# SSD scan of a decoder trunk: y formed in feature rows, two heads in the two column halves of the array

### Which function is being tuned?

```python
def step(s, inp):                                   # one chunk; s: the carried state
    xc, dtc, bc, cc = inp
    cum = jnp.cumsum(dtc * a, axis=1)
    seg = cum[:, :, None] - cum[:, None, :]
    decay = jnp.exp(jnp.where(causal[None, :, :, None, None], seg, -jnp.inf))
    cb = jnp.einsum('btgn,bsgn->btsg', cc, bc)
    w = cb[..., None] * decay * dtc[:, None]
    y = jnp.einsum('btsgh,bsghp->btghp', w, xc)
    y = y + jnp.einsum('btgn,bghpn->btghp', cc, s) * jnp.exp(cum)[..., None]
    to_end = jnp.exp(cum[:, -1:] - cum) * dtc
    s = jnp.exp(cum[:, -1])[..., None, None] * s + jnp.einsum('bsgh,bsghp,bsgn->bghpn', to_end, xc, bc)
    return s, y
```

### What does the change do?

For prompt chunks y is formed in feature rows at once. For each pair of heads, the x of a head (64 columns) is the loaded operand and the head's weights (128 columns) are streamed; the first head of a pair writes partitions 0 to 63 and the second 64 to 127 of one bank. The carried state is then multiplied in the same way, into the same place: the state of a head is loaded, and C times exp(cum) of that head is streamed. For that ScalarE forms exp(cum) of all heads (`carried`) and VectorE multiplies it with C (`weigh_c`), one chunk ahead. y_back and the two steps of `combine` on y are left out for prompt chunks; the sample chunk goes as before. y alternates between two banks. One of the two buffers of exp(cum) C lies where the first sample state is loaded, so that this load is issued after the seventh chunk.

```diff
--- before.py
+++ after.py
@@ -224,6 +224,7 @@
         (cr0, cr1, s0t), _ = region(T0, "ssd", [("cr0", [P, HG, P], F32), ("cr1", [P, HG, P], F32), ("s0t", [P, DB, P], F32)])
         cumrow = [cr0, cr1]
         s0 = [s00, s01]
+        cdec = [at("cdec0", [P, HG, P], off=scan0), at("cdec1", [P, HG, P], off=T0 + 8192)]
 
 
         qkv = [[at(f"qkv{gr}{k}", [P, SEQ], off=X1 + (3 * gr + k) * SEQ * 4) for k in range(3)] for gr in range(NG)]
@@ -426,8 +427,9 @@
         COPIES = (((2, 0, 256),), ((2, 256, 256),), ((2, 512, 256),), ((2, 768, 240), (2, 1008, 8)),
                   ((1, 0, 256),), ((1, 256, 240), (1, 496, 8)), ((0, 0, 112), (0, 112, 8)))
         assert all(sum(n for part in COPIES for g, _, n in part if g == gr) == ROWS[gr] - DS for gr in range(NG))
-        DSTEPS = [2] + [4] * 7 + [2]
+        DSTEPS = [1] + [2] * 8
         DSUM = sum(DSTEPS)
+        EL, WD = 2 * NT - 1, NCH + NT - 1
 
         def chunk(c):
             return (c * P, P) if c < NT else (SEQ, NS)
@@ -1043,8 +1045,16 @@
                     act.copy(xtok[0:n, :], A[0][0:n, :]).then_inc(a_copied, 1)
                     act.copy(bcb[0:n, 0:P + n], A[1][0:n, 0:P + n]).then_inc(a_copied, 1)
 
+                def carried(c):
+                    act.wait_ge(cr_in[c % 2], g * (80 if c % 2 == 0 else 64) + 16 * (c // 2 + 1))
+                    if c >= 2:
+                        act.wait_ge(b_ready, g * NT + c - 1)
+                    act.activation(cdec[c % 2][:, :, :], cumrow[c % 2][:, :, :], ACT.Exp).then_inc(el_done, 1)
+
                 def decay(c):
                     o, n = chunk(c)
+                    if 1 <= c < NT:
+                        carried(c)
                     act.wait_ge(seg_done, g * NCH + c + 1)
                     for h in range(HG):
                         ins = act.activation(dec[c % 2][0:n, h, 0:n], dec[c % 2][0:n, h, 0:n], ACT.Exp, bias=tokg[0:n, c, 0, h:h + 1], scale=1.0)
@@ -1054,7 +1064,7 @@
                             act.wait_ge(d_step, g * DSUM + sum(DSTEPS[:c - 1]))
                         act.activation(elg[:, c % 2, :], cumrow[c % 2][:, :, P - 1], ACT.Exp).then_inc(el_done, 1)
                     if c + 2 < NCH:
-                        act.wait_ge(el_done, g * NT + c + 1)
+                        act.wait_ge(el_done, g * EL + 2 * c + 1)
                         load_cumrow(c + 2)
 
                 def load_s0(hp):
@@ -1092,7 +1102,6 @@
                 act.dma_start(nc_scr[ds(g * 4, 4), :, :].rearrange("a p n -> p a n"), ncg[:, 2:6, :]).then_inc(nc_out, 16)
 
                 act.wait_ge(conv_done, g * 6 + 6)
-                load_s0(0)
                 load_s0(1)
                 for k in range(3):
                     z_part(k)
@@ -1104,6 +1113,8 @@
                     z_part(3 + c)
                     if c + 1 < NCH:
                         copy_in(c + 1)
+                    if c == NT - 2:
+                        load_s0(0)
                     if c + 2 < NCH:
                         decay(c + 2)
 
@@ -1580,6 +1591,12 @@
                     dve.tensor_tensor(dec[c % 2][0:n, :, 0:n], dec[c % 2][0:n, :, 0:n],
                                       bcb[0:n, P:P + n].unsqueeze(1).to_broadcast([n, HG, n]), ALU.mult).then_inc(w_done, 1)
 
+                def weigh_c(c):
+
+                    dve.wait_ge(el_done, g * EL + 2 * c)
+                    dve.tensor_tensor(cdec[c % 2][:, :, :], cdec[c % 2][:, :, :],
+                                      bc[:, 1, c * P:(c + 1) * P].unsqueeze(1).to_broadcast([P, HG, P]), ALU.mult).then_inc(w_done, 1)
+
                 def heads(a):
                     return a.rearrange("p (h e) -> p h e", e=64)
 
@@ -1587,31 +1604,33 @@
 
                     o, n = chunk(c)
                     b = g * DSUM + sum(DSTEPS[:c])
-                    if c < NT:
-                        dve.wait_ge(b_ready, g * NT + c + 1)
+                    if c == NT:
+                        dve.tensor_tensor(heads(ytok[0:n, :]), heads(A[3][0:n, :]),
+                                          tokg[0:n, c, 3, :].unsqueeze(2).to_broadcast([n, HG, 64]), ALU.mult).then_inc(d_step, 1)
+                        dve.wait_ge(d_step, b + 1)
+                        dve.tensor_tensor(ytok[0:n, :], ytok[0:n, :], A[2][0:n, :], ALU.add).then_inc(d_step, 1)
+                        return
+                    dve.wait_ge(b_ready, g * NT + c + 1)
                     if c == 0:
-                        dve.tensor_copy(ytok[:, :], A[2][:, :]).then_inc(d_step, 1)
                         dve.tensor_copy(st[:, :], A[4][:, :]).then_inc(d_step, 1)
                         return
-                    dve.tensor_tensor(heads(ytok[0:n, :]), heads(A[3][0:n, :]),
-                                      tokg[0:n, c, 3, :].unsqueeze(2).to_broadcast([n, HG, 64]), ALU.mult).then_inc(d_step, 1)
-                    if c < NT:
-                        dve.wait_ge(el_done, g * NT + c + 1)
-                        dve.tensor_tensor(heads(st[:, :]), heads(st[:, :]),
-                                          elg[:, c % 2, :].unsqueeze(2).to_broadcast([P, HG, 64]), ALU.mult).then_inc(d_step, 1)
+                    dve.wait_ge(el_done, g * EL + 2 * c + 1)
+                    dve.tensor_tensor(heads(st[:, :]), heads(st[:, :]),
+                                      elg[:, c % 2, :].unsqueeze(2).to_broadcast([P, HG, 64]), ALU.mult).then_inc(d_step, 1)
                     dve.wait_ge(d_step, b + 1)
-                    dve.tensor_tensor(ytok[0:n, :], ytok[0:n, :], A[2][0:n, :], ALU.add).then_inc(d_step, 1)
-                    if c < NT:
-                        dve.wait_ge(d_step, b + 3)
-                        dve.tensor_tensor(st[:, :], st[:, :], A[4][:, :], ALU.add).then_inc(d_step, 1)
+                    dve.tensor_tensor(st[:, :], st[:, :], A[4][:, :], ALU.add).then_inc(d_step, 1)
 
                 def add_skip(c):
 
                     o, n = chunk(c)
-                    dve.wait_ge(y_ready, g * NCH + c + 1)
+                    if c == NT:
+                        dve.wait_ge(y_ready, g + 1)
+                    else:
+                        dve.wait_ge(b_ready, g * NT + c + 1)
+                    y = A[0] if c == NT else A[2 + c % 2]
                     for m in range(XT):
                         ins = dve.scalar_tensor_tensor(out=xs[:, m, o:o + n], in0=xs[:, m, o:o + n],
-                                                       scalar=ecd[:, m, DB:DB + 1], in1=A[0][:, m * n:(m + 1) * n],
+                                                       scalar=ecd[:, m, DB:DB + 1], in1=y[:, m * n:(m + 1) * n],
                                                        op0=ALU.mult, op1=ALU.add)
                     ins.then_inc(yev_done, 1)
 
@@ -1619,6 +1638,8 @@
                 seg(1)
                 weigh(0)
                 for c in range(NT):
+                    if c + 1 < NT:
+                        weigh_c(c + 1)
                     combine(c)
                     weigh(c + 1)
                     if c + 2 < NCH:
@@ -2256,8 +2277,6 @@
                     o, n = chunk(c)
                     if c == 0:
                         pe.wait_ge(conv_done, g * 6 + 6)
-                    if c >= 2:
-                        pe.wait_ge(yev_done, g * NCH + c - 1)
                     if c == NT:
                         alone(pe)
                     for m in range(XT):
@@ -2269,29 +2288,33 @@
                 def scan(c):
 
                     o, n = chunk(c)
-                    pe.wait_ge(w_done, g * NCH + c + 1)
+                    pe.wait_ge(w_done, g * WD + (WD if c == NT else 2 * c + 1))
                     pe.wait_ge(xe_done, g * NCH + c + 1)
+                    if c >= 2:
+                        pe.wait_ge(yev_done, g * NCH + c - 1)
                     if c == NT:
                         alone(pe)
-                    for h in range(HG):
-                        pe.matmul(A[2][0:n, h * 64:h * 64 + 64], dec[c % 2][0:n, h, 0:n], xtok[0:n, h * 64:h * 64 + 64],
-                                  start=True, stop=True)
-                    if c == NT:
+                        for h in range(HG):
+                            pe.matmul(A[2][0:n, h * 64:h * 64 + 64], dec[c % 2][0:n, h, 0:n], xtok[0:n, h * 64:h * 64 + 64],
+                                      start=True, stop=True)
                         return
                     if c:
                         pe.wait_ge(d_step, g * DSUM + sum(DSTEPS[:c]))
-                        pe.matmul(A[3][:, :], bc[:, 1, o:o + n], st[:, :], start=True, stop=True)
+                    for m in range(XT):
+                        y = [A[2 + c % 2][64 * s:64 * s + 64, m * P:(m + 1) * P] for s in range(2)]
+                        for s in range(2):
+                            h = 2 * m + s
+                            pe.matmul(y[s], xtok[:, h * 64:h * 64 + 64], dec[c % 2][:, h, :], start=True, stop=c == 0)
+                        for s in range(2 if c else 0):
+                            h = 2 * m + s
```

(19 more changed lines are left out.)

### What does the profiler show before the change?

How to read it: one execution, slowest core, us unless ns; L and a number is a source line. 1 busy time by engine, 2 the same in 40 slices (tenths; PEclk the granted TensorE clock), 3 DMA queues, 4 the chain that set the end, 5 groups by cost and what they waited for, 6 DMA issues and landing times.

```text
span 3004.3 us, 45822 instructions
## 1 busy us (share of the span) xinstructions
PE 2873.7 (96%) x17461; PEld 2678.3 (89%) x17461; DVE 1380.9 (46%) x2423; ACT 800.2 (27%) x1948; POOL 803.6 (27%) x546
## 2 busy tenths in 40 slices
PE   7999999999999999999999996779999999999997
PEld 5989998899999889999999983339999999999997
DVE  5475556545664655112232325767743333333334
ACT  4443144224412531232323232212420000000004
POOL 2332233232323232321212101024032322232322
PEclk9999999999999999999999997989999999999998
DMA  5535334334424453021313138794011111111111
GB/s 177 170 96 172 100 115 138 116 116 133 156 74 140 117 163 104 27 62 43 87 50 87 50 105 229 223 297 150 22 43 43 43 50 43 43 43 43 50 47 65
DMA packets 334133, 302.99 MB, mean 101 GB/s; under 512 B 26320, under 2 KB 302336, under 8 KB 332328
## 3 DMA queue, kind: packets, MB, share of 16 engines
q1 hardware_dynamic: 249464, 243.09, 26.4%
q10 hardware_dynamic: 84456, 56.93, 6.3%
HBM read 250.81 MB, written 102.91 MB: 118 GB/s over the span
## 4 chain that ended last, share of the span: by engine, by line
PE 89%; DVE 3%; DMA 3%; issue 2%; ACT 1%; POOL 1%; ACTq 0%; SPq 0%; DVEq 0%; POOLq 0%
PE ps L2132 24%; PE ps L2134 23%; PE ps L2133 23%; PE ps L2277 2%; PE ps L2415 2%; PE ps L2394 2%; PE ps L2335 1%; PE ps L2332 1%; PE ps L2406 1%; PE ps L2499 1%; PE ps L2284 1%; PE ps L2283 1%; PE ps L2483 1%; PE ps L2540 1%; DMA wraw<-in_w_out_dram 1%
## 5 line engine op out<-in xcount | busy, mean ns | idle before, releaser
L2132 PE MATMUL ps<-hH,wH 128*128 128x368 f32 (+1 forms) x2208 | 741.2, 336 | 7.1 <-issue 2.5
L2134 PE MATMUL ps<-hH,wL 128*128 128x368 f32 (+1 forms) x2208 | 723.5, 328 | 0.0
L2133 PE MATMUL ps<-hL,wH 128*128 128x368 f32 (+1 forms) x2208 | 723.3, 328 | 0.0
L764 POOL CAST wH<-wraw 128x1024 fp32r<-128x1024 f32 (+1 forms) x178 | 199.5, 1121 | 1594.9 <-PE ps L2134 1267.4
L2132 PEld LDWEIGHTS ps<-hH,wH 128*128 128x128 f32 x2208 | 416.4, 189 | 32.4 <-issue 25.4
L766 POOL TENSOR_TENSOR wL<-wraw,wH 128x1024 fp32r<-128x1024 f32 (+1 forms) x178 | 440.8, 2476 | 14.3
L2133 PEld LDWEIGHTS ps<-hL,wH 128*128 128x128 f32 x2208 | 416.6, 189 | 0.5
L2134 PEld LDWEIGHTS ps<-hH,wL 128*128 128x128 f32 x2208 | 415.8, 188 | 0.0
L2132 PE MATMUL ps<-mH,wH 128*128 128x368 f32 (+1 forms) x1128 | 371.2, 329 | 2.9 <-issue 2.9
L2133 PE MATMUL ps<-mL,wH 128*128 128x368 f32 (+1 forms) x1128 | 369.8, 328 | 0.0
L2134 PE MATMUL ps<-mH,wL 128*128 128x368 f32 (+1 forms) x1128 | 369.6, 328 | 0.0
(11 more groups left out here) (394 smaller groups left out, 4595.1 us busy)
## 6 DMA issues: line engine op xcount, KB each, us to landing
wraw<-in_w_in_dram SPq DMA_DIRECT2D x92, 512.0 KB, 4.1
wraw<-in_w_up_dram SPq DMA_DIRECT2D x44, 512.0 KB, 3.8
ssdcr<-cum_scr ACTq DMA_DIRECT2D x32, 512.0 KB, 5.2
out_dram<-in_cache_kv_w_dram SPq DMA_DIRECT2D x16, 960.0 KB, 5.4
smkraw<-in_cache_kv_w_dram SPq DMA_DIRECT2D x45, 256.0 KB, 6.7
wraw<-in_w_down_dram SPq DMA_DIRECT2D x22, 512.0 KB, 3.6
smkraw<-in_cache_kv_w_dram SPq DMA_DIRECT2D x9, 1024.0 KB, 6.3
smvraw<-in_cache_kv_w_dram SPq DMA_DIRECT2D x35, 256.0 KB
```

The lines of the kernel that those rows point to most:

```text
L764: pool.tensor_copy(hi, a).then_inc(w_hi, 1)
L2132: pe.matmul(dst, hi, cols(mH[:, k, :], c), start=k == 0, stop=False)
L2133: pe.matmul(dst, hi, cols(mL[:, k, :], c), start=False, stop=False)
L2134: last = pe.matmul(dst, lo, cols(mH[:, k, :], c), start=False, stop=k == kt - 1)
```

### What were the times without the change?

| | |
|---|---|
| median of 3 runs | 3005.64 us (3004.57 to 3009.42) |
| profiled execution: time, span | 3006.18 us, 3004.3 us |
| TensorE matmul busy | 2873.7 us (96%) |
| TensorE weight loads busy | 2678.3 us (89%) |
| VectorE busy | 1380.9 us (46%) |
| ScalarE busy | 800.2 us (27%) |
| GpSimd busy | 803.6 us (27%) |
| granted TensorE clock, mean | 0.981 of full speed |

### What happened to the run time?

The kernel now needs 1.2% less time.

The changed kernel takes 2973.06 us (median of four runs, 2969.95 to 2973.42), the kernel before 3006.6 us beside it. The ratio is 0.9881 with a 95% interval of 0.9867 to 0.9896 (the quotient of the two medians is 0.9888): 1.2% faster, on the forecast of 2973 us and well inside its range.

A forecast was written before the change was run, and what follows sets the result against it. The prediction took TensorE's stream to bound the scan: 95 us removed less 62 us added gives 33 us less, so 2973 us, range 2957 to 3002 us.

The forecast's parts named there:

- TensorE's stream sets the time: Scan chunks: TensorE's matmuls run without a gap, other engines finish beneath them; the change is worth what it takes from TensorE's stream.
- What was removed: Scan on TensorE: transposes of y, heads' 16 passes and state times C leave, 3.08 us in seven chunks, 95 us in all.
- What was added: Scan on TensorE: 960 passes of 64 loaded and 128 streamed columns, taken at 65 ns each, 62 us.
- column halves behave like row halves: New scan passes: column halves overlap as the attention's row halves do, and half the columns load in half the time, some 54 ns.
- The allowance for shape changes: New scan passes on TensorE: 65 ns taken instead of some 54 ns a pass, for changes of the array's shape.
- The other side: New scan passes: column halves run one after the other, 960 at 107 ns cost 103 us, about 3014 us; slower 0.12.
- VectorE barely fits: Scan chunks: VectorE's load stays about 6.9 us while the chunk shrinks from 8.7 to about 7.6 us; should still fit.

### Why was the prediction right?

**Main cause.** The kernel became faster by 33.5 us (3006.6 to 2973.06 us, ratio 0.9881) because the products that form y run on both column halves of TensorE's array at the same time: an fp32 pass of 128 streamed columns then costs 55 ns of TensorE's stream, against 109 ns when neighbours use the same half. With the same passes put in the order first all of one half, then all of the other, the kernel took 3016.14 us beside 3010.14 us for the kernel before (ratio 1.0014, 1.0003 to 1.0026): the gain was gone entirely. A pass on one half does not stream faster by itself: in the kernel before, passes of 64 loaded and 512 streamed columns start 0.43 us apart, as full-width passes do.

**TensorE's stream sets the time.** The forecast said that in the scan only what leaves or enters TensorE's stream counts. It held in both directions. The span fell by 32.8 us and TensorE's busy time by 33.3 us. Four transposes per chunk put back, 32 times 0.44 us or 14 us by the rows, cost 16 us. Taking 30 us of work from VectorE, by leaving out most of the multiplication by C, gained nothing that the times show (2974.14 us, ratio 0.9893 against 0.9881).

**What was removed.** 3.08 us a chunk, 95 us in all, was read from distances between starts: four transposes 0.44 us, the heads' 16 passes 1.73 us, C times the state 0.91 us. The trace after has none of these for prompt chunks.

**What was added.** The forecast took 62 us for 960 passes: 54 ns each if the halves overlap, raised to 65 ns for changes of the array's shape. Measured, the 32 passes of a chunk take 1.75 us (55 ns each) and the borders 0.34 us, together 2.09 us or 65 ns a pass. With the shorter first chunks that makes 63 us, and the sum by the rows 95 - 63 = 32 us, of which the waits for VectorE took 1.2 us. The 54 ns came from a comparison in the trace: in the attention, products on alternating row halves advanced by 107 ns where the stream alone would have needed 215 ns, and a load of half the columns was taken at half the time. That column halves behave like row halves stood in no row of the kernel before; the mechanism was assumed, and it held. The allowance for shape changes was a guess, and that it came out at the measured size is luck. That the price belongs to the change between full and half width was shown by making one more such change in each chunk, which cost 12 us by the times (2985.78 us, ratio 0.9920) and 0.31 us a chunk or 10 us in the timeline, for an expected 11 us.

The Trainium skill, page "TensorEngine Tiling (Array Packing)", section Tiling Modes, says that tiles operate independently, and that changing the tiling mode drains the engine. The traces agree with the first, 55 against 109 ns a pass. The 0.34 us a chunk at the borders fit the second, though no run measures the emptying alone.

**The other side.** Had the halves run one after the other, the forecast gave 3014 us. The run with the halves in turn came to a ratio of 1.0014, 4 us above the kernel before or 3011 us on the scale of 3006.6 us. That it is so near is luck as well: the 3014 us held nothing for the borders (0.34 us a chunk, 11 us), and the run still overlaps where one half ends and the other begins (eight passes in 0.49 us instead of 0.87 us), which takes off 12 us.

**VectorE barely fits.** The operations on VectorE in a chunk of the changed kernel add up to 7.0 us (1.23, 2.07, 1.11, 1.21, 0.69 and 0.69 us) in some 7.7 us, close to the 6.9 us of the forecast (which adds single durations that overlap; by busy time the rows before give about 6.5 us). TensorE lost 1.2 us to it in the whole scan, nearly all in the seventh chunk of each group. It fits, but its operations changed: see below.

**What is not settled.** No run tells what of the 0.34 us at the borders is the array's emptying and what the loads that are not taken ahead there: at the first border the load starts together with its pass (both at 459.75 us), and inside the block 0.11 us before it (459.91 us for the pass at 460.02 us).

### What carries over to other kernels?

Where TensorE has no gaps, add up distances between starts for the passes that leave and enter; the count of passes misleads (here there were 264 more in 33 us less). Two heads of 64 features are worth pairing on the two column halves if their matmuls alternate in the program: the same work in two blocks gains nothing. Gather the half-width matmuls of a stage in one block, since each excursion to half width and back cost about a third of a microsecond, and price whatever moves to VectorE by the neighbours that it will meet there.

### What did the runs show that was not expected?

GpSimd's scaling of x (L790) got longer, 1873 ns in the mean of the scan instead of 1276 ns, and some operations of VectorE did, though none of them was changed. The timelines of VectorE and of GpSimd in the changed kernel:

```profile
457.34 1.23 DVE L1591 TENSOR_TENSOR ssde<-ssde,ssdbcb 128x1024 f32<-128x1024 f32 x1 [0.55 <-ACT ssdbcb L1046]
458.48 2.07 DVE L1560 TENSOR_TENSOR ssde<-ssdcr,smask 128x1024 f32<-128x1024 f32 x1
...
462.90 2.62 DVE L1618 TENSOR_TENSOR ssdst<-ssdst,elg 128x512 f32<-128x512 f32 x1 [0.18 <-PE ps L2311]
...
467.43 1.21 DVE L1560 TENSOR_TENSOR ssde<-ssdcr,smask 128x1024 f32<-128x1024 f32 x1
...
470.98 0.69 DVE L1618 TENSOR_TENSOR ssdst<-ssdst,elg 128x512 f32<-128x512 f32 x1 [0.17 <-PE ps L2311]
```

```profile
457.38 2.08 POOL L790 TENSOR_TENSOR ssdxe<-ssdxtok,tokg 128x512 f32<-128x512 f32 x1 [5.56 <-ACT ssdbcb L1046]
459.42 2.03 POOL L766 CAST wH<-wraw 128x1024 fp32r<-128x1024 f32 x1
461.53 3.44 POOL L768 TENSOR_TENSOR wL<-wraw,wH 128x1024 fp32r<-128x1024 f32 x1
```

L790 (1.05 us in the kernel before at this place) starts beside L1591 and lasts until 0.9 us after its end; L1560, issued meanwhile, ends 1.1 us after L790, which is about its length when nothing runs beside it (1.21 us at 467.43 us). So the three seem to run one after the other. In the same way L1618 takes 2.62 us beside L768 and 0.69 us at 470.98 us, where GpSimd does nothing. That late step is followed by the one wait of 0.28 us that TensorE has in these chunks, in the group's seventh chunk. In the other three groups L1618 takes 2.59 to 2.62 us beside L768 at the same place, and the seventh chunk is late as well. Over the scan L1618 has a mean of 1184 ns, where the same operation had 682 ns before. Not all of it is new, and not all goes one way: L1560 had such long cases before (1541 ns in the mean, now 1655 ns), and L1591 became shorter (1347 ns, now 1192 ns). Before the change, other operations of VectorE stood beside GpSimd's scaling of x (L788 there):

```profile
462.18 0.68 DVE L1603 TENSOR_TENSOR ssdytok<-ssdytok,ps 128x512 f32<-128x512 f32 x1
462.89 0.69 DVE L1606 TENSOR_TENSOR ssdst<-ssdst,ps 128x512 f32<-128x512 f32 x1
462.68 1.05 POOL L788 TENSOR_TENSOR ssdxe<-ssdxtok,tokg 128x512 f32<-128x512 f32 x1 [7.62 <-ACT ssdbcb L1044]
```

Both read one operand from a PSUM bank (`ps`), and all three keep their short times; one of them is a step on y that the change removed. Now operations with both inputs in SBUF meet GpSimd's. The Trainium skill, page "SBUF — State Buffer", section Who interferes with whom, says that a VectorE operation with two SBUF inputs contends with a GpSimd operation that reads SBUF. The summary for kernel authors on the same page of the Trainium skill adds that the second one to issue is blocked until the first finishes. The durations above agree with both. What TensorE lost by it is the 1.2 us named above; the rest hid in the time that VectorE had to spare.
